# Delta layer: the state's two products in alternating column halves, and the solve's products ordered by kind

### Which function is being tuned?

```python
M = (kb @ k.T) * strict_decay                       # 64 x 64
u, w = solve(I + M, v * beta), solve(I + M, kb * exp(gc))
v_new = u - w @ S
o = (q * exp(gc)) @ S + ((q @ k.T) * decay) @ v_new
S = S * exp(gl) + (k * exp(gl - gc)).T @ v_new
```

### What does the change do?

The state product w @ S and the product of the queries with the state are issued in turns, head by head; the queries' product, and with it the whole output of a tile, goes to the other chunk's partitions of `BO`. So z is loaded with its two chunks exchanged, in two transfers, and the copy of the transposed output reads its columns with the chunks exchanged back. In the solve all w products come first and have a signal of their own; the u products follow.

```diff
@@ SyncE
             def load_z(t):
-                sp.dma_start(flat(za[:, t % 2, :, :]), scr["z"][t, :, 0:H * P]).then_inc(z_in[t % 2], 16)
+                for own, other in zip(CHUNKS, OTHERS):
+                    sp.dma_start(flat(za[other, t % 2, :, :]), scr["z"][t, own, 0:H * P]).then_inc(z_in[t % 2], 16)
@@ ScalarE
             def solved(c):
-                act.wait_ge(R["wu"], c + 1)
-                since(act, R["vn"], 2 * c)
+                act.wait_ge(R["w"], c + 1)
                 for own, bank in zip(CHUNKS, (BX, B2)):
                     k_ = act.copy(wT[:, :, own], half(bank, 0))
                 k_.then_inc(R["wTc"], 1)
+                act.wait_ge(R["wu"], c + 1)
+                since(act, R["vn"], 2 * c)
                 act.copy(flat(u[:, :, :]), BO[:, :]).then_inc(R["wuc"], 1)
...
-                act.activation(flat(oT[:, t % 2, :, :]), BS[:, :], ACT.Copy, scale=gnT[:, 0:1]).then_inc(R["oTc"], 1)
+                by_chunk = lambda b: b.rearrange("p (h c t) -> p h c t", h=H, c=2)
+                act.activation(by_chunk(flat(oT[:, t % 2, :, :])), by_chunk(BS[:, :])[:, :, ::-1, :], ACT.Copy, scale=gnT[:, 0:1]).then_inc(R["oTc"], 1)
@@ TensorE
                 for h in range(H):
                     for own, bank in zip(CHUNKS, (BX, B2)):
-                        pe.matmul(half(bank, 0)[:, h, :], kb[own, c % 4, h, :], U[own, h, :], start=True, stop=True)
+                        mm = pe.matmul(half(bank, 0)[:, h, :], kb[own, c % 4, h, :], U[own, h, :], start=True, stop=True)
+                mm.then_inc(R["w"], 1)
+                for h in range(H):
                     for own in CHUNKS:
                         mm = pe.matmul(heads(BO)[own, h, :], U[own, h, :], vb[own, c % 4, h, :], start=True, stop=True)
                 mm.then_inc(R["wu"], 1)
...
                 for h in range(H):
                     mm = pe.matmul(BS[lo:hi, h * P:(h + 1) * P], wT[:, h, lo:hi], St[:, h, :], start=True, stop=True)
+                    pe.matmul(heads(BO)[OTHERS[c], h, :], qe[:, t % 4, h, lo:hi], St[:, h, :], start=h == 0, stop=False, skip_group_check=True)
                 mm.then_inc(R["wS"], 1)
-                for h in range(H):
-                    pe.matmul(BO[lo:hi, h * P:(h + 1) * P], qe[:, t % 4, h, lo:hi], St[:, h, :], start=h == 0, stop=False, skip_group_check=True)
...
-                    for own in CHUNKS:
-                        mm = pe.matmul(heads(BO)[own, h, :], A[own, t % 4, h, :], vn[own, h, :], start=False, stop=h == H - 1, skip_group_check=True)
+                    for own, other in zip(CHUNKS, OTHERS):
+                        mm = pe.matmul(heads(BO)[other, h, :], A[own, t % 4, h, :], vn[own, h, :], start=False, stop=h == H - 1, skip_group_check=True)
                 mm.then_inc(R["o_ps"], 1)
@@ VectorE
-                dve.wait_ge(z_in[t % 2], (t // 2 + 1) * 16)
+                dve.wait_ge(z_in[t % 2], (t // 2 + 1) * 32)
```

More of the change, by code:

```diff
@@ L651, in delta @@
         A0, A1, A2, BX, B1, B2, BS, BO = (ps(f"d_b{i}") for i in range(8))
-        pe_names = "qkvT qkT kk MTt X1 X2 TU1 TU2 wu wS kv o_ps oTt gates gcB0 lows"
+        pe_names = "qkvT qkT kk MTt X1 X2 TU1 TU2 w wu wS kv o_ps oTt gates gcB0 lows"
         act_names = "ss qkn vb ex qkTc MTc K1 K2 wTc wuc osq oTc e8 ln expd gcTc"
@@ L663, in delta @@
         CHUNKS = (slice(0, CH), slice(CH, P))
+        OTHERS = CHUNKS[::-1]
         def half(b, n):
```

### Where does the old version spend its time?

How to read it: one execution, slowest core, us unless ns; L and a number is a source line. 1 busy time by engine, 2 the same in 40 slices (tenths; PEclk the granted TensorE clock), 3 DMA queues, 4 the chain that set the end, 5 groups by cost and what they waited for, 6 DMA issues and landing times. The chain is left out here.

```text
span 3893.0 us, 64007 instructions
## 1 busy us (share of the span) xinstructions
PE 3681.9 (95%) x25552; PEld 2615.4 (67%) x25552; DVE 1713.1 (44%) x4404; ACT 1260.6 (32%) x3117; POOL 167.9 (4%) x193
## 2 busy tenths in 40 slices
PE   6999999979998888999999998999999999899998
PEld 3777777758887545666665445677767767677775
DVE  2443434445554244655555222221121122499996
ACT  1111111125553225655554001222122111355553
POOL 0000000011110000000000000000000000000100
PEclk8999999989999998999999999999999999899999
DMA  7111111143210011000002664111111111434433
GB/s 289 48 52 60 46 46 46 44 110 109 79 53 28 21 50 36 24 22 17 12 14 77 214 219 141 71 65 59 70 61 57 70 70 65 179 114 149 153 129 117
DMA packets 123523, 319.68 MB, mean 82 GB/s; under 512 B 38744, under 2 KB 57096, under 8 KB 118088
## 3 DMA queue, kind: packets, MB, share of 16 engines
q1 hardware_dynamic: 120568, 290.58, 20.5%
q0 software_dynamic: 2768, 26.47, 2.4%
HBM read 207.26 MB, written 109.74 MB: 81 GB/s over the span
## 5 line engine op out<-in xcount | busy, mean ns | idle before, releaser
L2373 PE MATMUL e_p<-e_hT,w_ahead 128*128 128x128 f32 x3264 | 410.7, 276 | 3.6 <-DMA shared<-w_in_o 3.6
L2373 PEld LDWEIGHTS e_p<-e_hT,w_ahead 128*128 128x128 f32 x3264 | 389.3, 193 | 11.7 <-issue 11.7
L535 PEld LDWEIGHTS a_p<-a_hT,w_even 128*128 128x128 f32 x3264 | 368.9, 193 | 9.4 <-issue 7.7
L535 PE MATMUL a_p<-a_hT,w_even 128*128 128x128 f32 x3264 | 369.1, 276 | 1.3 <-DVE a_hT L318 1.3
L550 PE MATMUL a_p<-w_even,a_hT 128*128 128x512 f32 (+2 forms) x1024 | 369.8, 522 | 0.0
L550 PEld LDWEIGHTS a_p<-w_even,a_hT 128*128 128x128 f32 x1024 | 193.9, 191 | 164.5 <-issue 115.4
L1696 DVE TENSOR_REDUCE q_mx<-q_sps 128x1 f32<-128x512 f32 (+4 forms) x320 | 181.5, 583 | 215.7 <-PE q_sps L1537 214.7
L2220 PE MATMUL c_b<-shared,c_oc 128*128 128x512 f32 x512 | 225.7, 601 | 11.6 <-DMA c_oc<-scr_ob 11.6
L2765 PE MATMUL h_b<-h_w,h_oT 128*128 128x512 f32 x512 | 236.6, 596 | 0.0
L2324 ACT ACTIVATE e_r<-e_p 128x512 f32<-128x512 f32 x66 | 39.4, 597 | 518.5 <-PE e_p L2379 299.0
L1625 ACT ACTIVATE q_P<-q_sps,q_mx 128x512 f32<-128x512 f32 (+4 forms) x320 | 190.7, 603 | 20.3 <-DVE q_mx L1701 15.5
(11 more groups left out here) (461 smaller groups left out, 5790.8 us busy)
## 6 DMA issues: line engine op xcount, KB each, us to landing
scr_qkg<-e_r SPq DMA_DIRECT2D x68, 512.0 KB, 2.6
h_rq<-scr_qkg SPq DMA_DIRECT2D x17, 2048.0 KB, 10.4
scr_iz<-e_r SPq DMA_DIRECT2D x34, 512.0 KB, 2.6
scr_qkv<-a_cv SPq DMA_DIRECT2D x17, 768.0 KB, 3.2
d_sc<-scr_qkv SPq DMA_DIRECT2D x17, 768.0 KB, 4.2
wa<-w_ada SPq DMA_DIRECT2D x8, 1536.0 KB, 16.2
w_ahead<-w_ada POOLq DMA_DIRECT2D x8, 1536.0 KB, 7.8
w_ahead<-w_in_o POOLq DMA_DIRECT2D x6, 2048.0 KB, 10.6
```

Source lines behind the costliest of these rows:

```text
L535: mm = pe.matmul(bank[g][:, (c % 4) * P:(c % 4 + 1) * P], w[:, k, c * P:(c + 1) * P], hT[:, p, k, :], start=k == 0, stop=k == KD - 1)
L2373: mm = pe.matmul(bank[n % 4][:, c * P:(c + 1) * P], w[k][:, a:a + P], hT[:, p, k, :], start=k == 0, stop=k == KD - 1)
```

### How fast was the old version?

| what | value |
|---|---|
| median of 3 runs | 3896.78 us (3894.89 to 3902.31) |
| the profiled execution's own time | 3894.74 us |
| its span in the trace | 3893.0 us |
| mean granted clock of TensorE | 0.975 of full speed |
| busy share of the span: TensorE / VectorE / ScalarE / GpSimd | 95% / 44% / 32% / 4% |
| from 900 to 1250 us, inside the delta layer's loop: TensorE / VectorE / ScalarE / GpSimd busy | 334.70 / 191.58 / 177.20 / 40.73 us of 350 |
| granted clock from 900 to 1250 us | 1.00 |

### What did the forecast say?

The prediction took TensorE to bound the delta stage, until a chain through other engines ends last; 0.4 + 0.6 + 1.15 = 2.15 us a step over 17 steps saves 36 us, giving 3861 us, 8 in 10 between 3847 and 3880.

### What happened to the run time?

Faster: a run takes 1.0% less time than it did.

| | before | after |
|---|---|---|
| median, us | 3899.55 (3894.89 to 3906.74, 4 runs) | 3855.9 (3852.64 to 3856.87, 4 runs) |
| ratio after / before | | 0.9895, 95% interval 0.9883 to 0.9907 |
| span in the trace, us | 3893.0 | 3850.9 |
| mean granted clock of TensorE | 0.975 | 0.975 |

A forecast was written before the change was run, and what follows sets the result against it.

The forecast's parts named there:

- TensorE is the limit here: Delta stage: TensorE is busy 334.7 of 350 us at clock 1.00, so shortening its stream shortens the time.
- Column halves overlap, and the state product's signal is not later: Each chunk's two state products: alternating column halves overlaps them, saving 0.92 us, with the state product's signal hardly later.
- the one pass of 0.92 us: Each chunk's state products: the time of one eight-record product, expected to vanish when both run in alternating column halves.
- the two overlaps that the prediction argued from: L1009's sixteen records in 1.09 us and L910's 32 half-width records in 1.15 us, cited as column halves overlapping.
- First chunk, 0.4 us kept: First chunk's state products: about 0.4 us of 0.92 stays, as VectorE's exponents and predicated copy would end behind TensorE.
- Second chunk, 0.6 us kept: Second chunk's state products: about 0.6 us of 0.92 stays, since the next state product follows VectorE's subtraction.
- The solve, 1.15 us: Solve ordered by kind: 2.94 us falls to one half of about 0.95 plus another of 0.65 to 0.95, saving about 1.15.
- the sum: Saving per delta step: 0.4 first chunk, 0.6 second chunk, 1.15 solve, together 2.15 us; 36 us over 17 steps.
- the other side: State products' halves do not overlap: signal 0.8 us later, 34 times, ending near 3905 us; slower was given 0.03.

### Why was the prediction right, and which terms were off?

The main cause of the gain is that TensorE now runs two products at once in its two column halves: w @ S and queries @ S of a chunk, eight records each, take 1.03 us together instead of 1.89 one after the other, twice in each of 17 steps. The step of the delta loop fell from 22.90 us to 20.47, and 1.18 of these 2.43 us are the pairs' (0.56 and 0.62). With the solve's new order alone the kernel took 3882.64 us against 3895.41 before; with the pairs overlapped as well, but the within-chunk products (A with the new values) left in their old place, which spoils the output and not the amount of work, it took 3860.96, and the step was 1.19 us shorter than with the solve's order alone. The whole change took 3855.9 against 3899.55, ratio 0.9895.

**TensorE is the limit here.** This held. The same records in less TensorE time made each step shorter, at an unchanged granted clock (0.975 over the run, 1.00 in the loop).

**Column halves overlap, and the state product's signal is not later.** This held: of the one pass of 0.92 us that the prediction took off each chunk's products, 0.86 went. With the two products in turns but in one half, sixteen records took 1.90 us and the step 22.05 us, the same as with the solve's order alone (22.03): the halves do it, not the turns. With the halves but without turns, the pair took 1.51 us and the kernel 3863.21 us: the turns are needed too, for the larger part of the overlap. VectorE's subtraction in the second chunk begins 1.13 us after the products' start, 1.12 before. Of the two overlaps that the prediction argued from, only one was the same case, the full-depth products of queries and keys whose halves are issued in turns; the pairs of within-chunk products differ in their input half too. The Trainium skill, page "TensorEngine Tiling (Array Packing)", section "Key Properties", says that different tiles of the array can load and multiply in parallel; the trace agrees, with the 0.01 us between the starts of the two products of a pair.

**First chunk, 0.4 us kept.** It was 0.56 us, and the term holds two things, of which the prediction had one. The one it named, exponents and predicated copy on VectorE, was right: that chain ends 6.19 us into the step before and after (1062.05 and 1064.29 us), so the round that needs the copy could only move up to it, from 6.59 to 6.25, and TensorE now waits 0.34 us a step there. These 0.34 us answer to the 0.4. The other was overlooked: before, TensorE also waited for the updated state ahead of the second chunk's products (0.27 us a step at its weight loads). With the update now starting ahead of the round and not behind its start, that wait is covered, and the stretch from the round to the products fell from 1.29 to 1.07 us; these are the other 0.22. With the halves but without turns the round started at the same 6.25 us, the wait was there, and the second chunk's products came 0.18 us later.

**Second chunk, 0.6 us kept.** It was 0.62 us, for the reason named: of the 0.86 the rest goes to VectorE's subtraction, for which TensorE now waits 0.16 us behind the round in between.

**The solve, 1.15 us.** The term was too large: 0.88 us, 2.94 to 2.06. It was above all the half that makes w that was mis-sized, at 0.65 to 0.95; it takes 1.04 us, the other, put at 0.95, 1.02. The sixteen records of the w half, 64 columns each, follow each other by (1.11 - 0.28) / 15 = 0.055 us, while 64x64 quadrant records of the same width follow by (0.68 - 0.28) / 15 = 0.027: alternating the two row halves, each with an output 128 wide, gave no second stream here. Their weight loads (PEld) come at 0.052 us a record ((0.97 - 0.19) / 15), so the load of 128 columns may be what holds them; that was not tried apart.

```profile
1076.51 0.97 PEld L977 LDWEIGHTS d_b<-d_TU,d_kb 64*128 64x128 f32 x16
```

The solve's new order takes six changes of matmul shape out of a step, and 0.88 us, which comes to 0.15 us a change. The Trainium skill, page "TensorEngine Tiling (Array Packing)", section "Key Properties", says that changing the tiling mode drains TensorE; the 0.15 us fits that, but no run here shows the drain by itself.

**A term that was not in the sum.** The sum had three terms, and a fourth stretch moved, in the favourable direction. Exchanging the output's chunks also sends the within-chunk products to the two off-diagonal quadrants of the array, while the next round of the inverse uses the diagonal ones. That round now starts before the products are through, and the stretch fell from 1.96 to 1.58 us. With these products sent back to the diagonal, and nothing else changed, the stretch was 1.96 us again, the step 20.84 and the kernel 3860.96 us. So 0.37 of the 2.43 us of a step were not in the sum, and it is by luck that they cover the 0.27 us by which the solve was overrated.

**The sum and the price of the other side.** 2.15 us a step was forecast, 2.43 measured (0.16 and 0.02 more in the two chunks, 0.27 less in the solve, 0.37 that was not in the sum); 3861 us forecast, 3855.9 measured. The case put up against the forecast, that the halves do not overlap, was priced too high. It put 0.8 us of delay on each of 34 chunks and an end near 3905 us. With both products in turns in one half, which is just that case, the kernel took 3883.36 us: behind the signal the next round of the inverse fills TensorE, and in the first chunk VectorE is still busy anyway, so a signal about 0.65 us later (w @ S done 1.74 us after the start of the products, 1.09 with the solve alone) moved the second chunk's state update by 0.02 us.

### What carries over to other kernels?

When two products share the moving operand but are written to different places, look for a layout that puts their outputs in opposite column halves and issue them in turns: here either alone gave none or less than half of the overlap. Order small products by shape (here a change cost 0.15 us), and check whether groups that follow each other use different quadrants: here the second then started under the first, for 0.37 us a step. Before a shorter stream of one engine is credited in full, look up when the other engine's next result is due, and which waits of today the new order will cover: here VectorE's chain up to the copy held back 0.52 of the first chunk's 0.86 us, and a wait that was covered gave 0.22 back.

### What did the runs show of the hardware that was not expected?

Matmuls that use different parts of the array do not start strictly in program order, so the word ahead of the prediction that all engines run their queues in program order is not exact for them. In the changed kernel the first records of the next round start at 1068.88 us, and records of the within-chunk products, which stand ahead of them in the program, at 1068.98, 1069.09 and 1069.19. With halves but no turns, the second product's first record starts at 1063.52 and three of the first product's at 1063.62 or later. In both cases the later group starts only when few records of the earlier one are left (six of sixteen, three of eight), so the order of issue still decides how much overlaps. The Trainium skill, page "TensorE: Matmul & The Clock Gate", section "Part 3: Packing small matmuls — row/col tiling", says that matmuls start and end in program order; the starts in these traces differ from that, and the measurement decides; the ends are modelled in a trace and show nothing of it.
